# Per-sequence forget sums in the sample attention of a hybrid decoder step

### What is the reference?

```python
def fox_sample(q, k, v, logf, k_past, v_past, logf_past):
    rev = lax.cumsum(lp32, axis=1, reverse=True) - lp32       # (8, 2048, 16)
    rev_t = jnp.transpose(rev, (0, 2, 1))
    cn_t = jnp.transpose(lax.cumsum(logf, axis=1), (0, 2, 1))
    lg_past = jnp.einsum('bqhd,bkhd->bhqk', q, k_past).astype(jnp.float32) * scale
    lg_past = lg_past + cn_t[..., :, None] + rev_t[..., None, :]
    ...
    p = jax.nn.softmax(jnp.concatenate([lg_past, lg_new], axis=-1), axis=-1)
    return (jnp.einsum('bhqk,bkhd->bqhd', p[..., :past], v_past)
            + jnp.einsum('bhqk,bkhd->bqhd', p[..., past:], v))
```

### Which lines change?

The log forget values are now gathered for one sequence at a time, 16 gathers of 16 rows on 16 partitions, for the next sequence while the present one is worked on. The scan and the subtraction run in every round, over 16 x 2048 elements, behind the query of the next sequence. TensorE waits for the sums of its own sequence, and the selection matrix has 16 rows and serves all of them. The input with page numbers repeated for each head is gone.

```diff
--- before.py
+++ after.py
@@ -702,11 +702,10 @@
         pg = sb("e_pg", [P, NB * PAGES], I32)
         lane = sb("e_lane", [P, NB * PAGES], I32)
         ik = sb("e_ik", [P, NB * PAGES], I32)
-        pf = sb("e_pf", [P, PAGES], I32)
-        il = sb("e_il", [P, PAGES], I32)
-        lf = sb("e_lf", [P, PAGES * PAGE])
-        rev = sb("e_rev", [P, PAGES * PAGE])
-        one = sb("e_one", [P, 1])
+        il = sb("e_il", [P, NB * PAGES], I32)
+        lf = sb("e_lf", [AH, PAGES * PAGE])
+        rev = sb("e_rev", [AH, PAGES * PAGE])
+        one = sb("e_one", [AH, 1])
         qp = sb("e_qp", [P, 8 * (P + 2 * TB)])
         kr = sb("e_kr", [P, RK, DA])
         vr = sb("e_vr", [P, RV, DA])
@@ -718,7 +717,7 @@
         pnT = sb("e_pnT", [TB, P])
         ov = sb("e_ov", [P, DA])
         oT = sb("e_oT", [P, 8, TB])
-        sel = sb("e_sel", [P, NB, HQ])
+        sel = sb("e_sel", [AH, HQ])
         maskn = sb("e_maskn", [P, TB])
         e_ps = pb("e_ps", [P, 4, 512])
 
@@ -785,7 +784,6 @@
             def _(sp):
                 sp.dma_start(pg[:, :], io["pages"].rearrange("b c -> (b c)").unsqueeze(0).to_broadcast([P, NB * PAGES])
                              ).then_inc(pg_in, 16)
-                sp.dma_start(pf[:, :], io["pages_by_head"]).then_inc(pg_in, 16)
 
                 def load_raw(g):
                     sp.dma_start(raw[:, 0:2, :], dr["uT"][X0 + 2 * g:X0 + 2 * g + 2].rearrange("a p n -> p a n")).then_inc(raw_in, 16)
@@ -820,9 +818,9 @@
                 load_new(0)
                 sp.dma_start(ident[:, :], io["ident"]).then_inc(const_in, 16)
                 sp.dma_start(tf[:, :, :], dr["facg"].rearrange("g p n -> p g n")).then_inc(const_in, 16)
-                for dst, src in ((mask_p, "mask_st"), (mask_s, "mask_ss"), (seqm, "seqm"), (ones, "ones"), (maskn, "mask_new")):
+                for dst, src in ((mask_p, "mask_st"), (mask_s, "mask_ss"), (seqm, "seqm"), (ones, "ones"),
+                                 (sel, "sel_hq"), (maskn, "mask_new")):
                     sp.dma_start(dst[:, :], io[src]).then_inc(const_in, 16)
-                sp.dma_start(sel[:, :, :], io["sel_hq"]).then_inc(const_in, 16)
                 load_sums(0)
                 load_group(0)
                 load_v(0)
@@ -881,19 +879,29 @@
                     pool.indirect_dma_start(vr[:, n % RV, :], None, io["cache_v"],
                                             bass.IndirectOffsetOnAxis(ik[:, n:n + 1], axis=0)).then_inc(v_in[n % RV], 16)
 
-                def forgets(c):
+                def forgets(b, c):
+                    n = PAGES * b + c
                     pool.indirect_dma_start(lf[:, c * PAGE:(c + 1) * PAGE], None, io["cache_f"],
-                                            bass.IndirectOffsetOnAxis(il[:, c:c + 1], axis=0)).then_inc(lf_in, 16)
+                                            bass.IndirectOffsetOnAxis(il[0:AH, n:n + 1], axis=0)).then_inc(lf_in, 16)
 
                 for c in range(PAGES):
-                    forgets(c)
+                    forgets(0, c)
                 for c in range(RK):
                     page_k(0, c)
                 for b in range(NB):
                     more = b + 1 < NB
                     for c in range(RK, PAGES):
                         page_k(b, c)
-                    for c in range(8):
+                        if more:
+                            if c == RK:
+                                pool.wait_ge(rev_out, b + 1)
+                            forgets(b + 1, c - RK)
+                    for c in range(4):
+                        page_v(b, c)
+                    if more:
+                        for c in range(PAGES - RK, PAGES):
+                            forgets(b + 1, c)
+                    for c in range(4, 8):
                         page_v(b, c)
                     if more:
                         for c in range(RK):
@@ -1026,9 +1034,9 @@
                     v.tensor_scalar(diagonal(qp, (DH, P), P, 8, TB, TB), q[DH:P, b % 2, :, :], DH ** -0.5, None, ALU.mult)
                     dve.drain().then_inc(q_out, 1)
 
-                def forget_sums():
-                    dve.wait_ge(lf_in, 16 * PAGES)
-                    v.tensor_tensor_scan(rev[:, :], one[:, :].to_broadcast([P, PAGES * PAGE]), lf[:, :], 0.0, ALU.mult, ALU.add)
+                def forget_sums(b):
+                    dve.wait_ge(lf_in, 16 * PAGES * b + 16 * PAGES)
+                    v.tensor_tensor_scan(rev[:, :], one[:, :].to_broadcast([AH, PAGES * PAGE]), lf[:, :], 0.0, ALU.mult, ALU.add)
                     dve.drain()
                     v.tensor_tensor(rev[:, :], rev[:, :], lf[:, :], ALU.subtract).then_inc(rev_out, 1)
 
@@ -1070,21 +1078,19 @@
                 v.memset(qp[:, :], 0.0)
                 v.memset(one[:, :], 1.0)
                 dve.wait_ge(lane_out, 1)
-                dve.wait_ge(pg_in, 32)
+                dve.wait_ge(pg_in, 16)
                 v.tensor_scalar(ik[:, :], pg[:, :], float(PAGE), None, ALU.mult)
-                v.tensor_scalar(il[:, :], pf[:, :], float(AH), None, ALU.mult)
+                v.tensor_scalar(il[:, :], pg[:, :], float(AH), None, ALU.mult)
                 dve.drain()
-                v.tensor_scalar(pf[:, :], lane[:, 0:PAGES], AH - 1, None, ALU.bitwise_and)
                 v.tensor_tensor(ik[:, :], ik[:, :], lane[:, :], ALU.add)
-                dve.drain()
-                v.tensor_tensor(il[:, :], il[:, :], pf[:, :], ALU.add)
+                v.tensor_tensor(il[:, :], il[:, :], lane[:, :], ALU.add)
                 dve.drain().then_inc(index_out, 1)
                 conv_edges(0)
                 dve.wait_ge(gc_in, 16)
                 for a in range(4):
                     conv(0, a)
                 query(0)
-                forget_sums()
+                forget_sums(0)
                 dve.wait_ge(const_in, 128)
                 for g in range(8):
                     new_scores(g)
@@ -1113,6 +1119,7 @@
                     matrix(g, 4)
                     if g < 7:
                         query(g + 1)
+                        forget_sums(g + 1)
                     after_matrix(g, 4)
                     if g < 7:
                         conv(g + 1, 3)
@@ -1250,12 +1257,12 @@
                         pe.wait_ge(oc_out, b)
                     for j in range(8):
                         nc.tensor.matmul(e_ps[:, 0, 0:TB], qp[:, j * P:(j + 1) * P], kn[:, b % 2, j, :], start=(j == 0), stop=False)
-                    nc.tensor.matmul(e_ps[:, 0, 0:TB], sel[0:AH, 0, :], ncn[:, b % 2, :], start=False, stop=True).then_inc(new_out, 1)
+                    nc.tensor.matmul(e_ps[:, 0, 0:TB], sel[:, :], ncn[:, b % 2, :], start=False, stop=True).then_inc(new_out, 1)
 
                 def scores(b, u):
                     if u == 0:
                         pe.wait_ge(sn_out, b + 1)
-                        pe.wait_ge(rev_out, 1)
+                        pe.wait_ge(rev_out, b + 1)
                     if u == 2 and b:
                         pe.wait_ge(d_out, b)
                     bank = e_ps[:, u, :]
@@ -1267,7 +1274,7 @@
                                                     kr[:, m % RK, j * P:(j + 1) * P], start=(j == 0 and c % 4 == 0), stop=False,
                                                     skip_group_check=True)
                         last.then_inc(k_used, 1)
-                    nc.tensor.matmul(bank, sel[:, b, :], rev[:, 512 * u:512 * u + 512], start=False, stop=True,
+                    nc.tensor.matmul(bank, sel[:, :], rev[:, 512 * u:512 * u + 512], start=False, stop=True,
                                      skip_group_check=True).then_inc(s_out, 1)
 
                 def turn(b, u):
@@ -2447,13 +2454,12 @@
         "ident": np.eye(P, dtype=f32), "ones": np.ones((P, P), f32), "ones_row": np.ones((1, T), f32),
         "mask_st": mask_st, "mask_ss": mask_ss, "mask_qk": mask_qk, "mask_new": mask_new,
         "seqm": (np.arange(TS)[:, None] // TB == np.arange(NB)[None, :]).astype(f32),
-        "sel_hq": (np.arange(P)[:, None, None] == AH * np.arange(NB)[None, :, None] + np.arange(P)[None, None, :] // TB).astype(f32),
+        "sel_hq": (np.arange(AH)[:, None] == np.arange(P)[None, :] // TB).astype(f32),
         "iota16": np.broadcast_to(np.arange(TOPK, dtype=f32), (P, TOPK)),
         "conv_old": group4(a["state_conv"][0].transpose(2, 0, 1)).reshape(SG, P, 4 * NB * 3),
         "group_par": group_par,
         "ssm_old": a["state_ssm"][0].reshape(NB, SG, 2 * P, SN).transpose(1, 3, 0, 2),
         "cache_k": cache_k, "cache_v": cache_v, "cache_f": cache_f, "pages": a["page_table"][:, ::-1],
-        "pages_by_head": np.repeat(a["page_table"][:, ::-1], AH, axis=0),
         "w_ba": tiles(a["w_br_att"][0]), "w_bs": tiles(a["w_br_ssm"][0]),
         "w_out": a["w_out"][0].reshape(KT, P, D).transpose(1, 0, 2), "w_query": tiles(a["w_query"][0]),
         "keysT": a["sub_keys"][0].reshape(2 * PH, NK, P).transpose(2, 0, 1),
```

### What did one profiled run look like?

The page is one execution under the profiler, slowest core; times in us unless marked ns, Lnnn a source line. Parts: engine busy times, 40 slices in busy tenths (PEclk is TensorE's granted clock), DMA queues, the critical chain, the costliest instruction groups (busy, mean ns, idle before and its releaser), DMA issues. The chain is left out here.

```text
span 5511.6 us, 59738 instructions
## 1 busy us (share of the span) xinstructions
PE 4289.4 (78%) x23669; PEld 3444.1 (62%) x23669; DVE 3337.7 (61%) x4550; ACT 855.4 (16%) x1210; POOL 1468.2 (27%) x1609
## 2 busy tenths in 40 slices
PE   9999999999789999899999899999999900000000
PEld 7999999999767776699789655555555500000000
DVE  2322222222256666533444597878879789999998
ACT  2212221221122222222344100000000000000000
POOL 0000000000143333100001122232222367777774
PEclk9999999999889999999999999999999955555555
DMA  4333323222276766532656799999999999999998
GB/s 153 120 120 106 103 101 104 102 101 103 62 248 243 248 247 226 215 117 105 218 173 207 267 418 421 418 395 419 421 421 420 421 375 410 410 410 410 410 410 331
DMA packets 336648, 1461.96 MB, mean 265 GB/s; under 512 B 84452, under 2 KB 113028, under 8 KB 196600
## 3 DMA queue, kind: packets, MB, share of 16 engines
q0 software_dynamic: 174304, 995.20, 45.3%
q1 hardware_dynamic: 131304, 430.86, 21.7%
q10 hardware_dynamic: 30768, 32.11, 1.7%
HBM read 1362.71 MB, written 94.75 MB: 264 GB/s over the span
## 5 line engine op out<-in xcount | busy, mean ns | idle before, releaser
L2213 DVE SCALAR_TENSOR_TENSOR i_acc<-i_row,i_cf,i_acc 128x2048 f32<-128x2048 f32 x571 | 1344.7, 2355 | 158.6 <-DMA i_row<-in_expert_v,i_ei 122.8
L2020 PE MATMUL i_p_h<-i_xT,i_ut 128*128 128x384 f32 x4096 | 1321.9, 486 | 0.0
L2020 PEld LDWEIGHTS i_p_h<-i_xT,i_ut 128*128 128x128 f32 x4096 | 778.3, 190 | 541.2 <-issue 0.2
L2329 POOL DMA_INDIRECT i_row<-in_expert_v,i_ei x576 | 546.9, 950 | 636.6 <-DVE i_acc L2213 513.1
L246 PE MATMUL a_acc<-a_xh,a_wh 128*128 128x288 f32 x3104 | 672.4, 298 | 18.1 <-DVE a_xl L466 13.5
L246 PE MATMUL a_acc<-a_xh,a_wl 128*128 128x288 f32 x3104 | 665.4, 296 | 0.0
L246 PE MATMUL a_acc<-a_xl,a_wh 128*128 128x288 f32 x3104 | 665.0, 296 | 0.0
L246 PEld LDWEIGHTS a_acc<-a_xh,a_wh 128*128 128x128 f32 x3104 | 499.6, 189 | 29.6 <-issue 25.9
L2204 DVE CUSTOM_DVE_ANT_0 i_row<-i_row,i_acc 128x2048 f32<-128x2048 f32 x192 | 433.2, 2285 | 126.7 <-DMA i_row<-in_expert_u,i_ei 124.2
L246 PEld LDWEIGHTS a_acc<-a_xl,a_wh 128*128 128x128 f32 x3104 | 500.8, 189 | 0.0
L246 PEld LDWEIGHTS a_acc<-a_xh,a_wl 128*128 128x128 f32 x3104 | 500.6, 189 | 0.0
(11 more groups left out here) (310 smaller groups left out, 5476.8 us busy)
## 6 DMA issues: line engine op xcount, KB each, us to landing
i_ut<-in_u_tiles SPq DMA_DIRECT2D x128, 1024.0 KB, 9.6
a_w<-in_w_in SPq DMA_DIRECT2D x97, 1024.0 KB, 4.9
f_w<-in_w_out SPq DMA_DIRECT2D x32, 1024.0 KB, 5.0
f_w<-in_w_query SPq DMA_DIRECT2D x32, 1024.0 KB, 5.1
tmp_uT<-a_out POOLq DMA_DIRECT2D x97, 288.0 KB, 2.4
tmp_Ha<-i_ho ACTq DMA_DIRECT2D x128, 192.0 KB, 9.2
f_w<-in_w_bs SPq DMA_DIRECT2D x16, 1024.0 KB, 4.8
c_csb<-tmp_cs SPq DMA_DIRECT2D x32, 288.0 KB, 5.8
```

The source lines that it names most:

```text
L2020: last = nc.tensor.matmul(p_h[:, e % 2, 0:ND], ut[:, e % RU, k * P:(k + 1) * P], xT[:, k, :], start=(k == 0), stop=(k == KT - 1))
L2213: v.scalar_tensor_tensor(acc, row[:, m % R, :], cf[:, j, k:k + 1], acc, ALU.mult, ALU.add).then_inc(row_used, 1)
L2329: pool.indirect_dma_start(row[:, m % R, :], None, table, bass.IndirectOffsetOnAxis(index, axis=0)).then_inc(row_in[m % R], 16)
```

### How fast was the old version?

| | |
|---|---|
| time, median of 3 (range) | 5512.45 us (5510.33 to 5513.36) |
| profiled execution | 5513.36 us, span 5511.6 us |
| second stage | about 1499 to 2250 us |
| round from 1720 to 1810 us: busy | PE 87.70, DVE 55.05, ACT 21.46, POOL 31.09 us of 90 |
| the same round: granted TensorE clock, DMA share | 0.94, 0.67 |
| TensorE in the whole stage, waiting for value pages | 1.9 us, 4 times |
| TensorE in the whole stage, waiting for key pages | 1.3 us, once |
| VectorE in the whole stage, waiting for the fifth chunk's product (line 970) | 67.2 us, 8 times |

### What did the forecast say?

TensorE was taken to bound the second stage, busy 87.70 of 90 us. 5512 + 24.5 (stops) - 2.5 (start) = 5534 us, taken as 5533, 8 in 10 between 5508 and 5545.

### Did it help?

The kernel now needs 0.79% more time.

The changed kernel takes 5559.28 us (median of 5, 5530.76 to 5568.92) beside 5513.36 us before (5510.33 to 5514.89); the ratio is 1.0079, 95% interval 1.0057 to 1.01. It is slower, by more than was forecast. The profiled execution is one of the shorter ones, span 5549.3 us against 5511.6 us, so its trace shows 38 of the 46 us. All of that is lost in the eight rounds of the second stage, which end at 2280.0 us in the trace of before and at 2321.2 us now; what follows them is 3.5 us shorter. (The rounds of before thus reach 30 us beyond the end given for the stage above, 2250 us.)

What follows compares the result with a forecast made beforehand.

Steps and rivals of the forecast that it cites:

- The main cause: Second stage: the scan on VectorE holds GpSimd's gathers, one before took 4.88 instead of 0.94 us, so TensorE waits.
- The delay: Seven groups: value page 5 issued about 4 us late, page 8 late by 3.7 us, TensorE losing 24.5 us in all.
- VectorE's own time: Behind the query: seven more scans and subtractions, 47.0 us in all; 6.72 us fit into 8.15 us idle, delaying nothing.
- The additional gathers: GpSimd: 112 more gathers of about 0.94 + 0.30 us, 15.5 us in a group, most falling where it waits for buffers.
- The gain at the start: At the start: 0.9 MB less of forget logs and 0.5 MB less of selection matrix give back 2 to 3 us.

### Why was the prediction wrong: the direction and the mechanism hold, two terms were missing?

The forecast was 5533 us, with 5508 to 5545 as its range; the change takes 5559 us, 46 us more than before where 20 were forecast. The sum was 24.5 us of stops of TensorE less 2.5 us gained at the start. It took a stop at its length and nothing for the clock behind it, and it had nothing for the product with 16 rows.

- **The main cause, and right.** The forecast said that the scan on VectorE holds GpSimd's gathers and that a value page which was already just in time then stops TensorE. Adding only the seven scans and subtractions to the old kernel costs 41 us (5550.6 against 5509.4). Taking them out of the changed kernel leaves 15 of its 46 us (5524.5 against 5509.4). In the changed kernel a gather under the scan takes 3.49 us instead of 0.94 and ends 0.76 us behind the scan.
- **The delay: near in size, in part by luck.** The forecast had value page 8, with which TensorE's third block of values starts, late by 3.7 us, by one gather (page 5) held 4 us under the scan, and TensorE stopped 3.5 us in each of seven rounds, 24.5 us. In a round of the changed kernel page 8 was late by 3.66 us, but by other parts: the gather of page 5 starts 0.01 us ahead of the scan and isn't held; that of page 6 takes 3.49 us, and that of page 7, under the subtraction, 2.12 us. Where page 5 did meet the scan, with the scans alone in the old kernel, it took 5.04 us and page 8 was late by 4.77. The seven stops of the changed kernel are 1.79 to 3.89 us, 19.5 us in all where 1.9 were before: 17.6 us more, not 24.5.
- **First missing term: the clock behind the stops.** Behind a stop of 3.81 us the granted clock was 0.50 for some 7 us, and a block of values took 9.98 us instead of 7.13. Five of the seven stops were followed by a slow block (8.80 to 9.98 us), two of 1.79 us were not (7.11). With the scans alone in the old kernel TensorE's busy time in the rounds grew by 20.1 us with the same instructions, beside 27.5 us more of idle time. In the changed kernel this term is an estimate of 14 us: the mean granted clock is 0.8836 in its eight executions on record and 0.8855 in the ten of the changed kernel with all value pages gathered ahead of the next sequence's key pages, which has no stop for a value page; by the span times what the clock lacks of 1.00 that is 646 against 632 us.
- **Second missing term: the product with 16 rows.** The forecast gave it no cost. With only this edit in the old kernel the time is 5526.0 us against 5510.6, 15 us more. In the trace the product and the one behind it start their successors 0.19 and 0.11 us later, in each of 32 blocks, 9.6 us. The rest fits a lower clock (0.8853 in the mean of 11 executions against 0.8862 of 20, an estimate of 7 us); how the product lowers the clock isn't shown.
- **VectorE's own time costs nothing that shows: right.** The scan and the subtraction fit into 8.15 us of idle time, of which 1.22 are left. With all value pages gathered ahead of the next sequence's key pages, and every scan and gather kept, the changed kernel takes 5522.9 us against 5510.6: VectorE has the same work, the two gathers are as long (3.49 and 2.12 us), but TensorE waits for no value page. So 12 of the 46 us stay, and about 34 come by the late page. With only four pages more ahead of the key pages it was still 5549.0 us, because page 12 then was the late one: six key gathers of 1.24 us stand in one piece, and whatever follows them loses the slack.
- **The additional gathers cost nothing that shows: right.** The changed kernel without its later scans still has all 112 of them and takes no more than the old kernel with the 16-row product alone (5524.5 and 5526.0 us).
- **The gain at the start isn't shown.** 2 to 3 us were forecast from the smaller loads, from no row. In the profiled executions the first block of scores starts at 1533.46 us instead of 1533.72; over the traces of the other kernels this start varies from 1531.6 to 1537.1, so a gain of this size can neither be read nor excluded.

The terms of the change are then: stops 17.6 us, the slower product and its successor 9.6, and the lower clock about 19 (an estimate from mean clocks of 0.8836 and 0.8862, 646 against 627 us), of which about 14 go with the stops. They come to 46 us, as measured (43 with TensorE's idle time as a whole, 14.7 us more, in place of the stops). In the profiled execution alone, TensorE's busy time grew by 26.0 us; half of 34 us more at half clock (85 against 51) makes 17 and the product 9.6. The same sum for the changed kernel with all value pages first is 2.3 us too high (18.2 against 15.9 us of busy time), which is how far it can be trusted.

### What carries over to other kernels?

When VectorE gets a long operation, look at what GpSimd is issuing at that moment, and at the first transfer behind it that was just in time: the order of the issues decides what the delay costs, and here moving six gathers took back about 34 of 46 us. Which gather a long operation meets can hang on a hundredth of a microsecond, so give such a delay a range. Price a stop of TensorE by the clock behind it too: with the scans alone in the old kernel, stops of 28 us went with 20 us of slower matmuls. In this kernel fewer rows in a product saved TensorE nothing and cost time, so a smaller selection matrix wasn't free.

### What did the runs show of the hardware?

- The scan takes 4.43 us over 2048 elements and the subtraction 2.28 us, on 16 partitions as on 128 (4.43 and 2.29).
- A gather that starts 0.14 us behind the scan's start takes 5.04 us, one that starts 0.01 us ahead of it 0.94.
- A GpSimd gather of 16 rows takes 0.86 us and one of 128 rows 0.94 us, each with 0.30 us behind it.
- A product of fp32 with 16 rows takes 640 ns in the mean where the one with 128 rows takes 594, and the full product behind it is slowed as well (1.16 against 1.05 us for its eight instructions).
- A multiplication with one input and a constant over 16 x 2048 elements took 1.22 us, and such operations held a gather too: one that met two of them took 2.26 us.
